# The last norm's gains as one 4 KB row, loaded in mid run and spread by TensorE

### Which function is being tuned?

```python
def rmsnorm(x, g):
    xf = x.astype(jnp.float32)
    y = xf * lax.rsqrt(jnp.mean(xf * xf, axis=-1, keepdims=True) + EPS)
    return (y * g.astype(jnp.float32)).astype(x.dtype)

for l in range(DEPTH):                     # DEPTH = 2
    h = rmsnorm(x, norm_mix[l])
    proj = h @ w_in[l]                     # 1024 x 1280
    u, q, k, v = split(proj)
    a = multiscale_pool(u, pool_w[l], pool_scale[l]) @ w_branch_pool[l]
    b = swa_sink_attention(rope(q), rope(k), v, sinks[l]) @ w_branch_attn[l]
    g_a, g_b = split(jax.nn.sigmoid(h @ w_gate[l] + b_gate[l]))
    x = x + (g_a * a + g_b * b) @ w_out[l]
    h2 = rmsnorm(x, norm_ffn[l])           # FFN of width 2816
    x = x + (jax.nn.silu(h2 @ w_ffn_gate[l]) * (h2 @ w_ffn_up[l])) @ w_ffn_down[l]
return rmsnorm(x, norm_final)
```

### Which lines change?

The gains are loaded as one row of 4 KB into one partition. The load stands in SyncE's queue ahead of the first chunk of layer 1 and waits until TensorE has used up the last gate and up chunk of layer 0's FFN, because the row lies where that layer's `n_lo` was. In the last strip of layer 1's FFN, after the first chunk of the up weights, TensorE multiplies a column of ones with each half of the row and so writes the gains to all 128 partitions of PSUM bank 6, folded. The last multiply reads them from there. The semaphore `diag_ready` is dropped, and its step is counted on `scaled`, with the same order of work.

In `DONE`, a label's entry is the number of chunks up to and with its last chunk. The two chunks of `ffn_both` are followed by 11 chunks of `down` in layer 0.

```diff
--- before.py
+++ after.py
@@ -249,7 +249,7 @@
         assert mixer_at + 8 * D_FF <= probsT_at
         hT = tile("hT", [P, HT // 2, P], at=mixer_at)
 
-        fgain = tile("fgain", [P, BANK], at=n_lo_at)
+        fgain = tile("fgain", [1, D_MODEL], at=n_lo_at)
 
         psum = ctx.enter_context(nc.psum_tensor("psum", [P, 8, BANK], F32))
 
@@ -263,6 +263,7 @@
         B_X2, B_FOLD = (2, 3), 3
         B_GU = ((4, 5), (6, 7))
         B_HID, B_DOWN = (0, 1), (2, 3)
+        B_FGAIN = 6
 
         def sem(name):
             return ctx.enter_context(nc.semaphore(name))
@@ -276,7 +277,8 @@
             "first_in", "x_in", "xe_in", "con_in", "poolw_in", "bias_in", "bias1_in", "fgain_in", "out_sent")]
         bias_split, bias_ready, root_split, root_parts_ready, y_lo_ready, normalising = [sem(n) for n in (
             "bias_split", "bias_ready", "root_split", "root_parts_ready", "y_lo_ready", "normalising")]
-        ones_ready, fold_ready, refolded = [sem(n) for n in ("ones_ready", "fold_ready", "refolded")]
+        ones_ready, fold_ready, refolded, fgain_spread = [sem(n) for n in (
+            "ones_ready", "fold_ready", "refolded", "fgain_spread")]
 
         n_hi_ready, n_lo_ready, y_hi_ready, o_hi_ready, m_hi_ready, h_hi_ready = [sem(n) for n in (
             "n_hi_ready", "n_lo_ready", "y_hi_ready", "o_hi_ready", "m_hi_ready", "h_hi_ready")]
@@ -285,7 +287,7 @@
             "e_squared", "e_step", "e_inverse", "e_rooted", "e_done")]
 
 
-        names = """x_turned n_ready squared summed mean_sq inverse rooted scaled diag_ready root_spread root_ready
+        names = """x_turned n_ready squared summed mean_sq inverse rooted scaled root_spread root_ready
             kv_moved q_moved u_moved turning k_rotated q_rotated k_turned kT_ready q_turned
             qT_ready pool_done pooled y_done y_ready tanh_done scores_done masked softmax_step shifted exps_done
             probs_ready probs_turned probsT_ready heads_done heads_moved mixing mixed mix_turned mT_ready x_mixed
@@ -304,12 +306,12 @@
                 if n == SLOTS + 1:
 
                     sp.wait_ge(e_done, 1)
+                if n == DONE[0, "down", 1]:
+
+                    sp.wait_ge(products, DONE[0, "ffn_both", len(STRIPS0) - 1])
+                    sp.dma_start(fgain[:], final_gain).then_inc(fgain_in, 16)
                 sp.dma_start(ring[:, n % SLOTS, 0:w], stream[OFFSETS[n]:OFFSETS[n + 1]].rearrange(
                     "(p w) -> p w", w=w)).then_inc(landed[n % SLOTS], 16)
-            for h in range(2):
-
-                sp.dma_start(fgain[h * HALF:(h + 1) * HALF], final_gain[h:h + 1].to_broadcast([HALF, BANK])
-                             ).then_inc(fgain_in, 16)
             for h, half in enumerate(HALVES):
                 sp.wait_ge(S[1]["x_done"], h + 3)
                 sp.dma_start(out[:, half], mix[:, half]).then_inc(out_sent, 16)
@@ -637,7 +639,7 @@
 
                 def spread():
 
-                    pe.wait_ge(s["diag_ready"], 1)
+                    pe.wait_ge(s["scaled"], 3)
                     pe.wait_ge(ones_ready, 1)
                     nc.tensor.matmul(psum[:, B_ROOT, 0:P], ones[:], diag[:], start=True, stop=True
                                      ).then_inc(s["root_spread"], 1)
@@ -924,6 +926,14 @@
                                                      ).then_inc(s["folded"], 1)
                                 if i and bank == b_gate and k == 0:
                                     turn_hidden(i - 1)
+                                if i == 2 and bank == b_up and k == 0:
+
+                                    pe.wait_ge(fgain_in, 16)
+                                    for h in range(2):
+                                        mm = nc.tensor.matmul(psum[h * HALF:(h + 1) * HALF, B_FGAIN, :],
+                                                              ones[0:1, h * HALF:(h + 1) * HALF],
+                                                              fgain[:, h * BANK:(h + 1) * BANK], start=True, stop=True)
+                                    mm.then_inc(fgain_spread, 1)
 
 
                 if l == 0:
@@ -1141,7 +1151,7 @@
                 nc.vector.tensor_scalar(half_rstd[:], (rstd, rstd_f)[l][:], 0.5, None, ALU.mult).then_inc(s["scaled"], 1)
                 nc.vector.tensor_tensor(root_ms[:], ms[:], rstd[:], ALU.mult).then_inc(s["scaled"], 1)
                 dve.wait_ge(s["scaled"], 2)
-                nc.vector.tensor_scalar(diag[:], ident, root_ms[:], None, ALU.mult).then_inc(s["diag_ready"], 1)
+                nc.vector.tensor_scalar(diag[:], ident, root_ms[:], None, ALU.mult).then_inc(s["scaled"], 1)
 
                 def spread_root():
                     dve.wait_ge(s["root_spread"], 1)
@@ -1341,10 +1351,10 @@
             mean(ms[:], psum[:, B_FOLD, 0:1]).then_inc(s["mean_sq2"], 1)
             dve.wait_ge(s["mean_sq2"], 2)
             nc.vector.reciprocal(inv[:], ms[:]).then_inc(s["inverse2"], 1)
-            dve.wait_ge(fgain_in, 32)
+            dve.wait_ge(fgain_spread, 1)
             dve.wait_ge(s["rooted2"], 2)
             for half in HALVES:
-                nc.vector.scalar_tensor_tensor(mix[:, half], xf[:, half], rstd[:], fgain[:, half], ALU.mult, ALU.mult
+                nc.vector.scalar_tensor_tensor(mix[:, half], xf[:, half], rstd[:], psum[:, B_FGAIN, half], ALU.mult, ALU.mult
                                                ).then_inc(s["x_done"], 1)
 
 
@@ -1402,7 +1412,7 @@
     stream = np.concatenate(parts)
     pool_w = np.ascontiguousarray(a["pool_w"].transpose(2, 0, 1, 3))
     gate_bias = np.ascontiguousarray(a["b_gate"].reshape(DEPTH, 4, BANK).transpose(1, 0, 2))
-    final_gain = a["norm_final"].reshape(2, BANK)
+    final_gain = a["norm_final"].reshape(1, D_MODEL)
     gains = np.stack([a["norm_mix"], a["norm_ffn"]], axis=1).reshape(2 * DEPTH * KT, P).T
     pscale = a["pool_scale"].reshape(DEPTH * N_GROUPS, P).T
     sinks = np.repeat(a["sinks"].reshape(DEPTH * PAIRS, 2).T, CHUNK, axis=0)
```

### What does the profiler show before the change?

How to read it: one execution, slowest core, us unless ns; L and a number is a source line. 1 busy time by engine, 2 the same in 40 slices (tenths; PEclk the granted TensorE clock), 3 DMA queues, 4 the chain that set the end, 5 groups by cost and what they waited for, 6 DMA issues and landing times.

```text
span 357.8 us, 3554 instructions; the slowest of 8 cores (352.4 to 357.8 us)
## 1 busy us (share of the span) xinstructions
PE 312.7 (87%) x1439; PEld 187.1 (52%) x1439; DVE 158.5 (44%) x163; ACT 140.7 (39%) x141; POOL 38.4 (11%) x45
## 2 busy tenths in 40 slices
PE   7699949997989799999999999999899976666664
PEld 7263427775756488888888876443233322221111
DVE  1322523793897868898898851040220000000003
ACT  2404527562667287768777623131022010110001
POOL 3422970044000000000000002200000000000000
PEclk9899969998999999999999999999999999999996
DMA  6999999999999999999999999999999999999950
GB/s 180 330 335 349 342 343 342 343 340 319 326 352 342 330 342 332 355 345 340 329 333 347 351 316 349 344 341 349 348 321 338 343 345 329 349 341 344 348 196 30
DMA packets 17239, 116.06 MB, mean 324 GB/s; under 512 B 2036, under 2 KB 2420, under 8 KB 4296
## 3 DMA queue, kind: packets, MB, share of 16 engines
q1 hardware_dynamic: 16576, 114.30, 94.1%
q10 hardware_dynamic: 520, 1.51, 1.5%
q0 software_dynamic: 128, 0.03, 0.1%
HBM read 115.57 MB, written 0.26 MB: 324 GB/s over the span
## 4 chain that ended last, share of the span: by engine, by line
PE 60%; DMA 24%; DVE 5%; POOL 5%; issue 3%; ACT 2%; SPq 1%; DVEq 0%; POOLq 0%; ACTq 0%
DMA ring<-stream 24%; PE psum L610 16%; PE psum L576 12%; PE psum L578 11%; PE psum L577 11%; PE psum L567 3%; PE psum L557 3%; DVE ring_lo L1085 3%; POOL turn_cos L1006 2%; ACT w_hi L331 1%; SPq L307 1%; PE psum L745 1%; POOL k_rot L1015 1%; POOL root_hi L982 1%; PE psum L715 1%
## 5 line engine op out<-in xcount | busy, mean ns | idle before, releaser
L1085 DVE TENSOR_TENSOR ring_lo<-ring,w_hi 128x2048 fp32r<-128x2048 f32 x47 | 107.7, 2302 | 39.9 <-ACT w_hi L331 39.5
L331 ACT ACTIVATE w_hi<-ring 128x2048 fp32r<-128x2048 f32 x47 | 89.6, 1915 | 45.8 <-PE psum L578 38.8
L610 PE MATMUL psum<-ring,nT 128*64 128x512 f32 (+2 forms) x288 | 60.0, 551 | 8.9 <-DMA ring<-stream 8.7
L576 PE MATMUL psum<-w_hi,n_lo 128*128 128x512 f32 (+1 forms) x120 | 47.5, 396 | 1.9 <-DVE n_lo L1093 1.9
L577 PE MATMUL psum<-ring_lo,n_hi 128*128 128x512 f32 (+1 forms) x120 | 46.0, 383 | 0.0
L578 PE MATMUL psum<-w_hi,n_hi 128*128 128x512 f32 (+1 forms) x120 | 46.0, 383 | 0.0
L610 PEld LDWEIGHTS psum<-ring,nT 128*64 128x64 f32 x288 | 19.7, 136 | 42.5 <-issue 39.0
L610 PE MATMUL psum<-ring,hT 128*64 128x512 f32 x88 | 22.8, 646 | 12.0 <-DMA ring<-stream 12.0
L599 PE MATMUL psum<-ring,nT 128*128 128x512 f32 (+1 forms) x64 | 26.6, 571 | 3.6 <-DMA ring<-stream 3.6
L576 PEld LDWEIGHTS psum<-w_hi,n_lo 128*128 128x128 f32 x120 | 22.9, 191 | 8.6 <-DVE n_lo L1093 2.7
L1257 DVE SCALAR_TENSOR_TENSOR gate<-psum,rstd,gate 128x512 f32<-128x512 f32 (+2 forms) x9 | 6.3, 702 | 47.5 <-PE psum L610 46.9
(11 more groups left out here) (185 smaller groups left out, 335.2 us busy)
## 6 DMA issues: line engine op xcount, KB each, us to landing
ring<-stream SPq DMA_DIRECT2D x101, 1024.0 KB, 18.3
ring<-stream SPq DMA_DIRECT2D x8, 768.0 KB, 30.4
ring<-stream SPq DMA_DIRECT2D x2, 512.0 KB, 31.3
con<-consts ACTq DMA_DIRECT2D x1, 608.0 KB, 15.0
x<-x_main SPq DMA_DIRECT2D x1, 512.0 KB, 6.6
poolw<-pool_w ACTq DMA_DIRECT2D x1, 512.0 KB, 19.6
xe<-x_extra ACTq DMA_DIRECT2D x1, 256.0 KB, 10.6
fgain<-final_gain SPq DMA_DIRECT2D x2, 128.0 KB, 26.2
```

The lines of the kernel that those rows point to most:

```text
L331: return nc.scalar.activation(dst, src, ACT.Copy, scale=scale)
L576: nc.tensor.matmul(out, lhs_lo[:, k, :], hi, start=start, stop=False)
L610: mm = nc.tensor.matmul(psum[h * HALF:(h + 1) * HALF, bank, 0:width], lhs(k), w[:, 2 * i + h, :], start=k == k_first, stop=k == k_last)
L1085: nc.vector.tensor_tensor(ring_lo[n % SLOTS][:, 0:WIDTHS[n]], ring[:, n % SLOTS, 0:WIDTHS[n]], w_hi[:, j % HI_SLOTS, 0:WIDTHS[n]].bitcast( ...
```

### How fast was the old version?

| | before |
|---|---|
| median of 2 runs | 364.99 us (360.13 and 369.86) |
| profiled execution, its own time | 359.97 us |
| its span, slowest core (core 5) | 357.8 us; the cores 352.4 to 357.8 us |
| PE busy | 312.7 us (87%) |
| DVE, ACT, POOL busy | 158.5, 140.7, 38.4 us |
| bytes moved by DMA | 116.06 MB, mean 324 GB/s |
| landing time of chunks issued from 162 to 174 us, median | core 5: 11.5 us; core 0: 10.0 us |
| issue of the two gain loads, start of the last multiply | 320.95 us, 354.65 us (core 5) |
| idle time of PE before late chunks of layer 1 (285 to 320 us) | 0.4 to 1.5 us each, until the chunk's DMA |
| mean granted clock of TensorE | 0.965 to 0.979 |

### Did it help?

Change in run time: +0.89%.

| | before | after |
|---|---|---|
| median of all runs | 360.76 us (10 runs, 359.60 to 372.64) | 363.77 us (11 runs, 362.64 to 372.72) |
| ratio after to before | | 1.0089, 95% interval 1.0069 to 1.0110 |
| profiled execution, its own time | 359.97 us | 364.05 us |
| span of the slowest core | 357.8 us | 362.0 us |
| bytes moved by DMA | 116.06 MB | 115.80 MB |

The change costs 0.89%, which is 3.2 us of 360 us. The highest times in both columns come from disturbed runs, which the ratio leaves out; the 364.99 us given for the kernel before, ahead of the change, was the middle of 360.13 us and one such run of 369.86 us.

A forecast was written before the change was run, and what follows sets the result against it. The weight stream was taken to bound the kernel. 360.0 us plus 2.2 for the stalled stream, less 0.3 for the removed loads, plus 0.1 for the PSUM read gave 362.0 us, range 359.2 to 365.8.

The forecast's parts named there:

- the weight stream: Whole kernel: it bounds the time, so DMA idle before the last chunk reaches the end unless something else gives it back.
- the new wait: SyncE's in-order queue, mid run: layer 1's first chunk, issued at 172.2 us before, now waits for a product at 180.4 us.
- The size of the idle: Near 181 us in mid run: the stream stands still for 1.5 to 3 us, called 2.2 us.
- The queue: DMA loads ahead of the wait: last chunk takes 11.9 us to land, so empty at 180.9 us; core 0 nearer 179 us.
- the restart: After the wait: held chunks go out from about 181 us, and some 1.5 us pass until their bytes flow.
- the time of the product: TensorE, end of layer 0's gate and up: the product that ends the wait comes at 180.4 us, as before the change.
- the two broadcast loads: Behind the last chunk: nothing waits for them; removing their 0.26 MB gains at most 0.8 us, counted as 0.3 us.
- The spread: TensorE, a stage waiting for chunks: two one-row products of 512 columns take about 0.5 us and are free.
- The read from PSUM: The last multiply, reading PSUM in place of SBUF: under 0.1 us more.
- The starting point: Base of the sum, the kernel before the change: 360.0 us.

### Why was the prediction too low: the right cause, its size halved?

- **What bounds the time.** The prediction said that the weight stream bounds the kernel, so that idle time of the DMA engines before the last chunk reaches the end. This held, but at a lower clock only in part (see the last point). The change leaves the DMA engines idle for 4.4 us a core near 180 us, and the kernel became 3.2 us slower (ratio 1.0089, 1.0069 to 1.0110). On a chip with a lower clock, a wait that holds the stream for six chunks in place of two left 12.4 us more idle and made the kernel 11.9 us longer.
- **What causes the idle.** The prediction named the new wait: the first chunk of layer 1 stands in SyncE's in-order queue behind the gain row's load, and that waits for a product three chunks later than the chunk's own slot needs. This is the main cause, and it is shown from both sides. With the load three places later in the queue, where the wait holds nothing back, and all else of the change kept, the kernel took 0.9931 of the time before (0.9888 to 0.9975, from two runs). With that wait alone added to the kernel before, it took 1.0111 (1.0067 to 1.0155).
- **The size of the idle: the step that failed.** The prediction counted 2.2 us, between 1.5 and 3 us; the trace shows 4.4 us a core. This is the largest term of its sum, and it was half of what was measured. The queue, the restart and, on the slowest core, the time of the product were mis-sized. The prediction reckoned mostly with a core whose queue was among the two deepest (chunks landing after 11.9 us), while most cores land after about 10 us. It took the landing time of the last chunk for the moment at which the queue is empty, but the share of the 16 DMA engines that is busy falls step by step, so some end long before the landing. On core 2 after the change the rate has fallen to 137 GB/s or less by 177.2 us and trickles at 27 GB/s until 180.2 us:

```profile
DMA  9876331100000000000000913799998999799976
GB/s 355 246 328 273 137 109 55 55 27 27 27 27 27 27 0 0 0 0 0 0 0 0 205 27 109 300 382 382 382 437 328 410 191 273 219 300 273 246 164 246
```

- **The restart.** The time from the issue of the held chunk until its bytes flow was put at 1.5 us. On the slowest core it was issued at 183.3 us and its bytes flowed from 185.3 us, 2.0 us; on core 1 it was issued at 179.5 us and they flowed from 180.2 us, 0.7 us. The Trainium skill, page "DMA: Bandwidth & Descriptors", section "Latency and other measured facts", states about 0.6 us from issue to first byte for loads issued by SyncE or ScalarE; core 1 comes near it with its 0.7 us, the slowest core with its 2.0 us doesn't agree, and for that core the measurement decides. On core 1, the held chunks from 174 to 182 us, and the rate from 176 to 188 us in slices of 0.3 us, where the 14 GB/s are the row:

```profile
L313 SPq DMA_DIRECT2D ring<-stream x4: 346/428/634, 179.5 to 180.9; - x4
```

```profile
GB/s 164 82 273 191 109 82 0 55 0 0 0 0 0 14 82 137 218 82 437 382 300 410 437 437 410 273 328 355 410 437 246 300 273 328 164 300 137 219 382 218
```

- **When TensorE's product comes.** The wait also ends with TensorE, not at a fixed time. The product that came by 180.4 us before came at 183.0 us on the slowest core after, whose TensorE was nearly a chunk behind; on the other seven it came at 178.9 to 180.7 us. That core had the longest idle, 5.8 us, and its 362.0 us set the time. Its last load ahead of the wait landed at 180.9 us, just when the prediction had its queue empty, so there the late product, 2 us after the 181 us reckoned with, made about half of the excess.
- **What the removal gives.** The prediction counted 0.3 us, because the two broadcast loads stand behind the stream in the queue and nothing waits for them. Nothing does, but they cost time: with only these loads taken away the kernel took 0.9972 of its time (0.9944 to 0.9999, so nearly nothing is possible too), about 1.0 us less, and TensorE's last 16 matmuls ran in one piece of 3.65 us, where core 0 of the kernel before had 12, a wait and 4 over 4.12 us. That is 0.5 us; the rest of the 1.0 us was not located. The sum with measured terms is 4.4 - 1.0 = 3.4 us, beside 3.2 us measured; 4.4 us is the mean of the cores, and the slowest had 5.8 us. Both terms had been put too low, and as they have opposite signs, the errors partly cancelled.
- **What the additions cost.** The spread was put at 0.5 us and takes 1.07 us, because each of the two statements is two matmuls in the trace; the row that was read for it counted four matmuls and not four statements. It lies in a stage where TensorE waits for chunks, and was rightly called free. The read from PSUM costs nothing (0.87 us for 0.88 us).
- **The starting point.** The sum began at the 360.0 us of the profiled run and added 2.0 us, where 3.2 us were measured. That base was sound: the median of ten runs of the kernel before is 360.76 us, so it was 0.8 us low. Beside the 364.99 us listed for it, the median of two unlike runs, the predicted 362.0 us reads as a gain of 3.0 us, while the kernel in fact became slower. A prediction should say which base its change is counted from. The measured 363.77 us lies inside the range of 359.2 to 365.8 us.
- **What stays open.** On a chip with mean granted clocks of 0.85 to 0.93, the wait alone left 8.3 us of idle but cost 4.1 us (2.4 to 5.7 us), so part of the idle was slack there. The traces show TensorE behind the stream in layer 1 of such a kernel. With the load placed three chunks later, core 0, with a mean clock of 0.87, has its first wait for a chunk after 285 us at 346.7 us; with the wait alone added to the kernel before, at the same clock, it has its first at 333.4 us:

```profile
346.74 2.33 PE L612 MATMUL psum<-ring,hT 128*64 128x512 f32 x8 [0.40 <-DMA ring<-stream]
```

```profile
333.35 2.33 PE L613 MATMUL psum<-ring,hT 128*64 128x512 f32 x8 [0.59 <-DMA ring<-stream]
```

How much idle such a core takes without loss was not measured. How exactly loads at the end of an in-order queue slow the chunk ahead of them wasn't isolated either.

### What carries over to other kernels?

A small load put into the queue of a stream brings its wait with it: everything behind it in the queue is held until that wait ends. Place it where the stream's own wait already implies its condition. Here that is three chunks later, and with it the kernel was no slower than before, where the change as made lost 0.9%. To price a hold, subtract from it only what the least deep queue still contains, less the time in which that queue thins out, and add the restart. A stream that waits for nothing in any row can still lose time: look at the DMA share in fine slices, since the consumers with chunks in hand show no wait.

### What did the runs show of the hardware that I had not expected?

- The 16 DMA engines don't run dry together. On core 2 the rate fell from 355 to 27 GB/s over 2.4 us and stayed there for another 1.8 us until the last chunk had landed, at a mean busy share of 0.06, which is one engine of 16.
- From the issue of a 1 MB chunk into an empty queue to its first bytes took 2.0 us on core 5 and 0.7 us on core 1, in one execution.
- Two loads of 128 KB that stand behind the last chunk in the same queue, and that nothing waits for, cost about 1.0 us (0 to 2 us).
